# Constant matmuls of 512 columns, at more places of TensorE's program

### What is the reference?

```python
def hybrid_layer(x, ...):
    h = rmsnorm(x, norm1)
    proj = h @ w_in                      # split into q, k, v, u, g, merge
    ...                                  # dilated window attention; conv + RG-LRU scan, * gelu(g)
    mixed = gates[:, :, 0] * (attn @ w_proj_attn) + gates[:, :, 1] * (lru_out @ w_proj_lru)
    x = x + mixed @ w_out
    h2 = rmsnorm(x, norm2)
    return x + moe_ffn(h2, ...)          # top-1 of 4 groups, then top-2 of 4 experts in it

def moe_ffn(h, wg, bg, we, be, w_gate, w_up, w_down):
    ...                                  # router: logits, group, two experts, weights "combine"
    for e in range(N_EXPERTS):           # 16
        act = jax.nn.silu(xt @ w_gate[e]) * (xt @ w_up[e])
        out = out + combine[:, e:e + 1] * (act @ w_down[e]).astype(jnp.float32)
```

### What does the change do?

A constant matmul now multiplies the ones with 512 columns (128 before): of `y_h`, which is set to zero at the start, or of `act_h`. Their number at a layer's start goes from 32 to 18 (layer 0) and 12 (layer 1), and 3 and 6 stand behind the transposes of the two token tiles. In the router there are 3 behind the last transposes, 13 behind the logits (12 before) and 3 ahead of the first gather. Six more stand ahead of the last scatter of the expert part.

```diff
--- before.py
+++ after.py
@@ -43,8 +43,6 @@
 M_UNITS = NE * 6
 UNITS = W_UNITS + M_UNITS
 SLOTS = 3
-WARM = 32
-WARM_ROUTER = 12
 RAW = 6
 
 
@@ -696,7 +694,8 @@
                                                        ).then_inc([flow.y_low0, flow.y_low1][half], 1)
 
 
-            nc.vector.memset(ones[:, :].bitcast(f32), 1.0).then_inc(table_zero, 1)
+            nc.vector.memset(ones[:, :].bitcast(f32), 1.0)
+            nc.vector.memset(y_h[:, 0:512].bitcast(f32), 0.0).then_inc(table_zero, 1)
             nc.vector.memset(g8[:, :, :], -3.0e38).then_inc(table_zero, 1)
             nc.vector.memset(e8[:, :, :], -3.0e38).then_inc(table_zero, 1)
             nc.vector.memset(rank[:, :, :], 0.0).then_inc(table_zero, 1)
@@ -1168,10 +1167,10 @@
                 for t in range(NT):
                     route(t, range(4))
 
-            def keep_warm(count):
+            def keep_warm(count, b=1, rows=y_h):
 
                 for _ in range(count):
-                    mm(bank[1][:, 0:P], ones[:, :], ones[:, :], start=True, stop=True)
+                    mm(bank[b], ones[:, :], rows[:, 0:512], start=True, stop=True)
 
             def moe(flow, l):
                 def two_units(i, j, x, out, k0, start, stop):
@@ -1219,12 +1218,13 @@
 
                             eng.wait_ge(flow.he_ready0, l * (PAIRS + 1) + i + 2)
                         two_units(i, 4 + half, ae, bank[1 + half], 0, True, True)
+                keep_warm(6, 0, act_h)
                 scatter(flow, l, PAIRS, (0, 1), True)
 
             eng.wait_ge(table_zero, 5)
             for l in range(LAYERS):
                 rounds, added = (more * MORE, more + 1) if l else (0, 1)
-                keep_warm(WARM)
+                keep_warm(12 if l else 18)
                 eng.wait_ge(const_in, 32)
                 for t in range(NT):
                     eng.wait_ge(xn_ready, l * 2 + t + 1)
@@ -1234,6 +1234,7 @@
                                                   ident[:, :])
                         if t == NT - 1 and c % 2:
                             ins.then_inc(xT_done, 1)
+                    keep_warm(3 + 3 * t)
                 for i in range(NG):
                     kind, b = GROUP_KINDS[i], i % 2
                     outs = [pair[b][:, 0:512], pair[b][:, 512:1024]]
@@ -1343,10 +1344,11 @@
                 eng.wait_ge(x2T_ready, l * 4 + 3)
                 route(0, range(4, KD)).then_inc(logits_done, 1)
                 transpose_tile(l, 1)
+                keep_warm(3, 0)
                 eng.wait_ge(x2T_ready, l * 4 + 4)
                 route(1, range(4, KD)).then_inc(logits_done, 1)
                 zero_sums(main, l)
-                keep_warm(WARM_ROUTER)
+                keep_warm(13)
                 eng.wait_ge(table_zero, 7)
                 eng.wait_ge(sel_ready, l + 1)
                 mm(pO[:, 64:80], tri[:, :], sel[:, 0, :], start=True, stop=True)
@@ -1354,6 +1356,7 @@
                 mm(pO[:, 80:96], tri[:, :], sel[:, 1, :], start=False, stop=True).then_inc(rank_done, 1)
                 mm(pS[:, 0:NE], ones[:, :], sel[:, 0, :], start=True, stop=False)
                 mm(pS[:, 0:NE], ones[:, :], sel[:, 1, :], start=False, stop=True).then_inc(total_done, 1)
+                keep_warm(3)
                 gather_first(main, l, l)
                 settled(eng)
                 more = eng.value_load(flag[0:1, 0:1], min_val=0, max_val=1)
```

### What does the profiler show before the change?

The page is one execution under the profiler, slowest core; times in us unless marked ns, Lnnn a source line. Parts: engine busy times, 40 slices in busy tenths (PEclk is TensorE's granted clock), DMA queues, the critical chain, the costliest instruction groups (busy, mean ns, idle before and its releaser), DMA issues.

```text
span 1134.9 us, 16066 instructions
## 1 busy us (share of the span) xinstructions
PE 1096.0 (97%) x6506; PEld 787.4 (69%) x6506; DVE 531.3 (47%) x757; ACT 395.1 (35%) x516; POOL 10.6 (1%) x27
## 2 busy tenths in 40 slices
PE   7999899999989999999899989999999999999996
PEld 7987789998874444444498868999988644444443
DVE  5759757856741111111267695586666411111112
ACT  5575346555321111111155743475543111111111
POOL 0000000000000000000000000000000000000000
PEclk8999999999989999999989999999999699999999
DMA  8444443445459999999754345434383699999994
GB/s 331 152 146 148 185 150 148 149 149 234 193 223 361 424 422 421 422 422 422 323 186 169 129 148 195 146 134 144 129 331 131 251 402 422 422 422 422 422 421 164
DMA packets 42677, 301.14 MB, mean 265 GB/s; under 512 B 4736, under 2 KB 5376, under 8 KB 6528
## 3 DMA queue, kind: packets, MB, share of 16 engines
q1 hardware_dynamic: 41184, 296.06, 65.9%
q10 hardware_dynamic: 1440, 4.33, 1.0%
HBM read 299.33 MB, written 1.05 MB: 265 GB/s over the span
## 4 chain that ended last, share of the span: by engine, by line
PE 86%; DVE 7%; ACT 3%; issue 2%; DMA 1%; SPq 0%; POOL 0%; ACTq 0%; POOLq 0%; DVEq 0%
PE pS L1184 30%; PE pair L1096 7%; PE pair L1097 7%; PE pair L1098 7%; PE pair L1077 5%; PE pair L1079 5%; PE pair L1078 5%; PE pS L1119 3%; PE pO L1119 3%; PE pS L1257 2%; PE pair L1108 2%; DVE low L642 2%; PE pair L1109 1%; PE pS L1269 1%; ACT high L340 1%
## 5 line engine op out<-in xcount | busy, mean ns | idle before, releaser
L642 DVE TENSOR_TENSOR low<-raws,high 128x2048 fp32r<-128x2048 f32 x88 | 200.7, 2289 | 123.7 <-ACT high L340 123.7
L340 ACT ACTIVATE high<-raws 128x2048 fp32r<-128x2048 f32 x88 | 168.2, 1915 | 44.0 <-PE pair L1098 24.6
L1184 PE MATMUL pS<-wide,s 128*64 128x512 f32 x768 | 171.0, 594 | 0.0
L1096 PE MATMUL pair<-act_h,high 128*128 128x256 f32 x512 | 148.5, 290 | 5.1 <-DVE act_l L727 5.1
L1097 PE MATMUL pair<-act_l,high 128*128 128x256 f32 x512 | 145.9, 285 | 0.0
L1098 PE MATMUL pair<-act_h,low 128*128 128x256 f32 x512 | 145.8, 285 | 0.0
L1077 PE MATMUL pair<-high,act_h 128*128 128x512 f32 x352 | 142.1, 404 | 0.5 <-DVE act_l L905 0.5
L1079 PE MATMUL pair<-high,act_l 128*128 128x512 f32 x352 | 138.3, 393 | 0.0
L1078 PE MATMUL pair<-low,act_h 128*128 128x512 f32 x352 | 138.1, 392 | 0.0
L1184 PEld LDWEIGHTS pS<-wide,s 128*64 128x64 f32 x768 | 53.7, 137 | 101.7 <-issue 100.5
L1184 PE MATMUL pS<-raws,s 128*64 128x512 f32 x384 | 118.6, 609 | 0.0
(11 more groups left out here) (215 smaller groups left out, 1689.2 us busy)
## 6 DMA issues: line engine op xcount, KB each, us to landing
raws<-stream SPq DMA_DIRECT2D x136, 1024.0 KB, 5.3
wide<-stream SPq DMA_DIRECT2D x96, 1024.0 KB, 13.1
v<-stream SPq DMA_DIRECT2D x16, 1024.0 KB, 13.8
at<-stream SPq DMA_DIRECT2D x16, 1024.0 KB, 11.6
s<-stream SPq DMA_DIRECT2D x16, 1024.0 KB, 13.5
at<-blockdiag ACTq DMA_DIRECT2D x2, 1024.0 KB, 5.8
v<-norm_rows ACTq DMA_DIRECT2D x3, 512.0 KB, 5.8
xs<-x_in SPq DMA_DIRECT2D x2, 512.0 KB, 4.7
```

The costliest lines, as they stand in the source:

```text
L340: nc.scalar.activation(high[:, s, :], raws[:, s, :], ACT.Copy).then_inc(high_ready, 1)
L642: nc.vector.tensor_tensor(low[:, s, :], raws[:, s, :], high[:, s, :].bitcast(f32), ALU.subtract).then_inc(low_ready, 1)
L1096: mm(o, high[:, slot, w], xh[:, k, :], start=k == 0, stop=False)
L1184: ins = mm(out[rows, :], x[:, k0 + k, rows], ring[2 * j + a][:, k * 512:(k + 1) * 512], start=start and k == 0, stop=stop and k == 3)
```

### How fast was the old version?

| | before |
|---|---|
| time, median of 3 (us) | 1138.37 (1138.28 to 1138.46) |
| the profiled execution's own time (us) | 1136.71 |
| its span in the trace (us) | 1134.9 |
| TensorE busy | 1096.0 us, 97% |
| VectorE busy | 531.3 us, 47% |
| ScalarE busy | 395.1 us, 35% |
| share of the chain that ended last: PE, DVE, ACT | 86%, 7%, 3% |
| mean granted clock of TensorE | 0.976 |

### What happened to the run time?

The kernel now needs 1.5% less time.

| | before | changed |
|---|---|---|
| time, median of 4 runs each (us) | 1138.41 (1138.28 to 1138.82) | 1121.77 (1120.94 to 1122.77) |
| the profiled execution's own time (us) | 1136.71 | 1122.54 |
| its span in the trace (us) | 1134.9 | 1120.7 |
| TensorE busy (us) | 1096.0 | 1090.2 |
| mean granted clock | 0.976 | 0.992 |

The ratio is 0.9854, with a 95% interval of 0.9837 to 0.9871: 16.6 us less by the medians. The two traces differ by 14.2 us. Later, beside the experiments, the kernel before took 1133.4 to 1140.3 us in 29 runs (medians 1137.7 and 1136.0), and the changed kernel 1122.9 us (ratio 0.9883, interval 0.9867 to 0.9899). The difference is thus known to about 3 us, and what follows counts in the traces.

The account below looks back on a forecast made before the run. TensorE was taken to bound the kernel almost everywhere (97% busy). Terms of 4 + 6.6 + 1.5 + 1 = 13 us, lowered to 11 us for one stretch holding only in part, gave 1127 us, range 1122 to 1134.

Parts of the forecast that it names:

- Start of layer 1: At layer 1's start, twelve 512-column matmuls at full clock let transposes end about 572 instead of 577.6; 4 of 5.6 us counted.
- Gathers: Behind each router, the gather's second half goes from 3.41 to 1.74 us; two halves give 3.3 us per layer, 6.6 together.
- The first expert matmuls and the route of layer 1 about 1.5 us more in all.: Behind the routers, the first expert matmuls, and layer 1's route, gain about 1.5 us more in all at full clock.
- That the shift behind the router reaches the end: The expert loop starts earlier and its transfers start with its first used unit, so the shift reaches the end.
- Start of layer 0: Layer 0's start waits for a weight transfer; an estimated 1 us is gained there.
- I expect one stretch to hold only in part, so 11 us: Of the half-clock stretches, one holds full clock only in part, so the sum of 13 us becomes 11 us.
- The strongest way to the other side: Clock falls anyway; 0.47 us per 512-column matmul at layer starts and in routers, on the path: about 1142 us; slower 0.06.

### Why was the prediction wrong in size, and where it was right?

The prediction was 1127 us, in a range of 1122 to 1134; the kernel took 1121.77 us, 0.2 us below the range. The direction and the stretches were right; several sizes were wrong, and one reason. The steps that failed are the price of the first expert matmuls and of layer 1's route (1.5 us forecast, 3.5 measured), the 2 us taken off because one stretch would hold the clock only in part (both routers and the start of layer 1 held it), and 1 us at the start of layer 0 (0.5 us were lost there). The 0.2 us by which the time missed the range is less than the spread between executions: the 14.2 us between the two traces, taken from the median before, would lie in the range, and so does the later median of the changed kernel, 1122.9 us.

The main cause of the measured gain is that the constant matmuls of 512 columns keep TensorE at full clock behind both routers. In the traces this is 10.4 of 14.2 us, counted from the last route matmuls to the second group of 16 expert matmuls. With the matmuls made 128 columns wide again, in all the new places and with the same operand, both routers fell to a granted clock of 0.50, took 21.05 and 20.96 us instead of 15.23 and 15.06, and the kernel took 1134.3 us. Idle time alone does not explain it: with only the width changed, TensorE waited 0.78, 0.33 and 0.65 us in layer 1's router and the clock stayed at 1.00, while the narrow matmuls left 0.50 us there and it fell. Whether the width itself counts, or what comes with it, such as fewer weight loads in the same time, was not separated. The Trainium skill (TensorE: Matmul & The Clock Gate, Part 1: The HAM clock gate) states that the array's clock has two states, 1.2 GHz by default and 2.4 GHz that activity releases; the traces agree on the two levels, with 0.50 or 1.00 granted, and 3.41 us or 1.79 us for the same 16 matmuls of the gather. A busy TensorE was not enough here: the gather of the kernel before filled it for 4.00 of 4.00 us and stayed at 0.50.

The second cause, 4.3 us, is at the start of layer 1, and it is hardly the clock: 32 constant matmuls held TensorE while the normalized tiles were ready, and the change makes them 12. With 12 narrow ones in the kernel before, and half clock left as it was, the stretch from the last scatter to the first dense matmul took 10.31 us, against 10.32 in the changed kernel and 14.60 before. With 32 wide ones at full clock it took 14.25 us, so the clock alone gains 0.35.

Point by point:

- *Start of layer 1, forecast 4 us.* The trace shows 4.28. The size was right: VectorE's split of the first weight unit was counted as the next wait behind the transposes, though the 1.6 us set aside for it came from no row, which leaves some luck. The reason given, twelve matmuls "at full clock", was only half right: the number did it, and the clock added nothing to it. With 12 constant matmuls alone ahead of the transposes, that split is the last wait at either clock (10.31 us with narrow ones at half clock, 10.31 us with wide ones at full clock).
- *Gathers, forecast 6.6 us.* They took 7.09 and 7.08 us before, and 3.65 and 3.64 after: 6.9 us. Right.
- *"The first expert matmuls and the route of layer 1 about 1.5 us more in all."* This term was mis-sized. The first 16 expert matmuls fell from 5.00 and 4.70 us to 3.58 each, 2.5 us together, and the stretch from the route to the gather of layer 1 from 7.63 to 6.71 us, 0.9 more: 3.5 us. The rows for it, 4.70 against 3.58 us, stood in the chain of waits of the kernel before, and layer 0 had them too.
- *That the shift behind the router reaches the end.* Right: from the second group of expert matmuls in layer 0 to the last scatter, 221.09 us before and 221.08 after; from there to the end in layer 1, 232.16 and 232.14 us. TensorE is the bound of that loop, and it moves as one piece.
- *Start of layer 0, forecast 1 us.* Wrong: the route of layer 0 came 0.5 us later. The first dense matmul waits there for the first weight unit, whose split began when its transfer had landed, at 11.70 us (11.29 before); the matmul started at 16.95 us (16.53 before), and the clock had fallen again during the wait: the granted clock is 0.50 from 18 to 20 us in both kernels. The constant matmuls of the changed kernel had ended at 13.1 us.
- *"I expect one stretch to hold only in part, so 11 us" of a sum of 13.* This step failed. The clock held through both routers and the start of layer 1, in both traces of the changed kernel. It did not hold at the start of layer 0, whose whole term was 1 us. For a kernel without the added places it would have been a fair guess: the kernel with the added places taken out lost the clock in part in layer 0's router (16.22 us), and so did the kernel with the width alone (17.57).
- *The strongest way to the other side, about 1142 us if the clock fell all the same.* It did not happen. Its price was too high for the one case that came near it. In layer 0's router, with only the width changed, the clock fell ahead of the route; it rose again among the 12 wide matmuls (4.24 us on the chain) and was back for the gather behind them, and that router still took 17.57 us against 20.14.

The account from 11 us forecast to 16.6 measured: 2.1 from the deduction (the terms add up to 13.1), 1.1 from the terms, and 2.5 because the profiled execution of the kernel before was 1.7 us below that kernel's median and the changed one 0.8 us above its own. That last part is spread between executions: the kernel before ranged from 1133.4 to 1140.3 us later on.

The added places themselves are the smallest part. Without any of them the kernel took 1126.1 us, with those in the router alone 1123.0, with all 1122.9. The one trace without them shows 1 us of loss against 3 us between the medians. It was the fastest of four executions, with a mean granted clock of 0.989 where the other three had 0.986 and all of the changed kernel 0.992 to 0.994, so part of the loss is probably more time at half clock in executions that were not traced; where in them it fell is not known.

### What carries over to other kernels?

In these runs narrow matmuls filled TensorE almost from end to end and the clock stayed at half, and wide ones in the same places kept it up. So look at the granted clock behind matmuls that only keep it up, not at their busy share, and try wider ones before more of them. They are also work ahead of what follows, so count how long they hold TensorE after their wait is over; where that is on the chain, a smaller number gains (here 4.3 us at half clock and 3.9 at full). And a clock that falls costs all dense work behind it until it is back, so price each piece of that work (here gather, expert matmuls and route) from the same piece at full clock.

### What did the runs show of the hardware?

A gather of 128-column matmuls filled TensorE without a gap and stayed at half clock: in the kernel before, 4.00 of 4.00 us busy from 330 to 334 us, at a granted clock of 0.50. In the kernel that had only its constant matmuls widened, the four matmuls that zero the sums and about the first half of 12 constant ones, all of 512 columns, ran at 0.50 in layer 0's router; the clock rose among these 12 (0.50 granted up to 329.5 us, 1.00 from 330.0), and the same gather behind them ran at 1.00.

A wide constant matmul costs 0.234 us at full clock (3.04 us for 13, in the changed kernel's second router), and the same shape 0.47 us at half clock (1.89 us for the 4 that zero the sums, in the kernel before). The Trainium skill (TensorE: Matmul & The Clock Gate, "Wait — 56ns, not 53.3ns?") gives N / 2.4 + 2.5 ns and N / 1.2 ns from start to start, about 216 and 427 ns for 512 columns; the measured ones are 8% and 11% longer.
